# S5's input products on stacked parts, the conv inputs staged by another engine, and gate slabs in runs of four

**Profiler page.** How to read it: one execution, slowest core, us unless ns; L and a number is a source line. 1 busy time by engine, 2 the same in 40 slices (tenths; PEclk the granted TensorE clock), 3 DMA queues, 4 the chain that set the end, 5 groups by cost and what they waited for, 6 DMA issues and landing times.

```text
span 1997.4 us, 37261 instructions
## 1 busy us (share of the span) xinstructions
PE 1916.8 (96%) x14666; PEld 1757.9 (88%) x14666; DVE 1152.7 (58%) x1573; ACT 818.3 (41%) x1107; POOL 392.5 (20%) x431
## 2 busy tenths in 40 slices
PE   4999999999999999899999899999999999999995
PEld 2878888888888999889999889999988899999995
DVE  4456666665554777867669666555854233433444
ACT  3423323322222544354444454776753233323342
POOL 1000000000000666656685470000100000000000
PEclk9999999999999999999999999999999999999998
DMA  9999999999998444333443445444448867777443
GB/s 388 375 391 358 354 355 351 360 347 344 351 359 346 140 141 131 117 118 125 149 128 109 140 132 163 164 161 163 149 169 317 291 257 269 267 287 256 163 149 125
DMA packets 132064, 472.51 MB, mean 237 GB/s; under 512 B 15424, under 2 KB 18432, under 8 KB 131920
## 3 DMA queue, kind: packets, MB, share of 16 engines
q1 hardware_dynamic: 125712, 448.38, 62.4%
q0 software_dynamic: 4480, 16.01, 2.2%
q10 hardware_dynamic: 1728, 6.07, 0.8%
HBM read 461.68 MB, written 8.72 MB: 236 GB/s over the span
## 4 chain that ended last, share of the span: by engine, by line
PE 85%; POOL 4%; issue 3%; DMA 3%; DVE 3%; ACT 1%; SPq 0%; POOLq 0%; DVEq 0%; ACTq 0%
PE m L428 18%; PE m L430 17%; PE m L429 17%; PE m L499 7%; PE m L501 7%; PE m L500 7%; PE aux L453 5%; DMA ada<-in_ada 3%; PE aux L602 2%; PE aux L570 1%; PE m L485 1%; PE aux L540 1%; PE m L486 1%; PE m L487 1%; POOL s_tmpp L1427 1%
## 5 line engine op out<-in xcount | busy, mean ns | idle before, releaser
L428 PE MATMUL m<-h_hi,w_hi 128*128 128x320 f32 x2560 | 805.2, 315 | 15.0 <-issue 12.4
L430 PE MATMUL m<-h_hi,w_lo 128*128 128x320 f32 x2560 | 792.7, 310 | 0.0
L429 PE MATMUL m<-h_lo,w_hi 128*128 128x320 f32 x2560 | 792.4, 310 | 0.0
L950 DVE TENSOR_TENSOR w_lo<-w_raw,w_hi 128x1024 fp32r<-128x1024 f32 x325 | 420.7, 1310 | 487.4 <-ACT w_hi L634 486.1
L634 ACT ACTIVATE w_hi<-w_raw 128x1024 fp32r<-128x1024 f32 x325 | 339.9, 1055 | 519.7 <-PE m L430 493.6
L428 PEld LDWEIGHTS m<-h_hi,w_hi 128*128 128x128 f32 x2560 | 482.1, 188 | 48.2 <-issue 40.3
L429 PEld LDWEIGHTS m<-h_lo,w_hi 128*128 128x128 f32 x2560 | 482.4, 188 | 0.8
L430 PEld LDWEIGHTS m<-h_hi,w_lo 128*128 128x128 f32 x2560 | 482.2, 188 | 0.0
L649 ACT ACTIVATE w_hi<-w_raw 128x1024 fp32r<-128x1024 f32 x131 | 138.6, 1059 | 359.8 <-PE m L501 326.9
L499 PE MATMUL m<-h_hi,w_hi 128*128 128x320 f32 x896 | 282.5, 315 | 0.0
L501 PE MATMUL m<-h_hi,w_lo 128*128 128x320 f32 x896 | 276.9, 309 | 0.0
(11 more groups left out here) (257 smaller groups left out, 1880.4 us busy)
## 6 DMA issues: line engine op xcount, KB each, us to landing
w_raw<-in_w SPq DMA_DIRECT2D x456, 512.0 KB, 4.6
ada<-in_ada SPq DMA_DIRECT2D x288, 512.0 KB, 6.5
gate_ring<-in_ada SPq DMA_DIRECT2D x96, 512.0 KB, 5.7
x_head<-in_x ACTq DMA_DIRECT2D x8, 640.0 KB, 12.6
x<-in_x POOLq DMA_DIRECT2D x8, 640.0 KB, 5.8
out_y<-x SPq DMA_DIRECT2D x6, 640.0 KB, 3.5
part_b<-b_x POOLq DMA_DIRECT2D x8, 344.0 KB, 6.5
pad_b<-part_b POOLq DMA_DIRECT2D x4, 688.0 KB, 5.7
```

The source lines that it names most:

```text
L428: mm(out, w_hi, hi[:, k, :], start=k == 0, stop=False)
L429: mm(out, w_hi, lo[:, k, :], start=False, stop=False)
L430: last = mm(out, w_lo, hi[:, k, :], start=False, stop=k == nk - 1)
L950: tt(W_LO[:, c % RING], RAW[:, c % RING].rearrange("p (k n) -> p k n", k=2), W_HI[:, c % RING].bitcast(F32), SUB).then_inc(w_lo_done, 1)
```

**Old kernel.**

| what | value |
|---|---|
| median of three runs | 1999.16 us (1997.81 to 2000.6) |
| the profiled execution: time, span | 1998.96 us, 1997.4 us |
| busy: TensorE, VectorE, ScalarE, GpSimd | 1916.8, 1152.7, 818.3, 392.5 us |
| S5 input matmuls (three lines) | 192, each of 32 rows by 328 columns |
| S5 output matmuls | 128 |
| gate matmuls | 768, 128 rows onto 32 outputs, 256 columns |
| weight slab, issue to landing (median) | 4.6 us |
| mean traffic | 237 GB/s |

**Reference program.**

```python
mod = c @ w_ada + b_ada;  shift, scale, gate = split(mod, 3)
h = rmsnorm(x) * (1 + scale) + shift
a_b, a_c, a_x, a_g, b_x, b_g, c_u, c_g = split_cols(h @ w_in)
conv_in = a_c * a_x                       # its last 2 rows are an output (the conv state)
out_a = a_b * causal_conv3(conv_in) * silu(a_g)
u = c_u in groups of 16 channels          # S5
bu = einsum('gpi,btgi->btgp', bb, u)      # complex bb: two real products
h_s5 = complex scan of bu;  y = einsum('gip,btgp->btgi', c, h_s5) + d * u
out_c = gelu(y) * sigmoid(gelu(y) @ w_glu + b_glu) * silu(c_g)
mixed = concat(out_a, out_b, out_c) @ w_out       # out_b: a gated recurrence
x = x + gate * mixed;  y = rmsnorm(x)
```

**Modification.**

- The S5 input product: the parts of `bb` and `u` are made early, written to DRAM, and read back so that 32 rows of each of four combinations lie over the 128 partitions (hi, hi, lo, lo of `bb` over hi, lo, hi, lo of `u`). One matmul over 128 rows replaces three over 32, and adds lo*lo.
- The copies of the last conv inputs move from GpSimd to ScalarE, ahead of the eviction of the third unit.
- Gate slabs have six places instead of four and are taken four at a time, behind every third or fourth slab.

```diff
+            def b_parts_out(i):
+                sp.wait_ge(bb_ready, i + 1)
+                for n, part in enumerate((BBH, BBL)):
+                    sp.dma_start(b_parts[i, n].rearrange("p c u n -> p c (u n)"), part[:].bitcast(F32)).then_inc(bb_out, 16)
+            def u_parts_out(u):
+                sp.wait_ge(uu_lo_done, u + 1)
+                for n, part in enumerate((UU_HI, UU_LO)):
+                    sp.dma_start(u_parts[u, n], part[:].bitcast(F32)).then_inc(u_out, 16)
+            def b_stack_in(u):
+                for n in range(4):
+                    for c in range(2):
+                        sp.dma_start(BS[32 * n:32 * n + 32, :, c, :].bitcast(F32), b_parts[u // 2, n // 2, :, c, u % 2].rearrange(
+                            "(j r) n -> r j n", r=32)).then_inc(stack_in, 16)
+            def u_stack_in(u):
+                sp.wait_ge(u_out, 32 * (u + 1))
+                for n in range(4):
+                    sp.dma_start(SS[32 * n:32 * n + 32].bitcast(F32), u_parts[u, n % 2].rearrange(
+                        "(j r) w -> r j w", r=32)).then_inc(stack_in, 16)
...
+            sp.wait_ge(part_out[0], 32)
+            sp.wait_ge(bb_out, 32 * 4)
+            b_stack_in(0)
+            for m in range(N_H, SLAB_B):
+                w_in(m)
+                u, c = divmod(m - N_H, SPG)
+                if m == N_H + 1:
+                    u_parts_out(0)
+                if m == N_H + 3:
+                    u_stack_in(0)
+                if u < N_A - 1 and c == 14:
+                    u_parts_out(u + 1)
+                if 0 < u < N_A and c == 1:
+                    sp.wait_ge(bu_done, 4 * u + 1)
+                    b_stack_in(u)
+                    u_stack_in(u)
...
             def s5_in_(u, j):
                 if j == 0:
-                    pe.wait_ge(bbu_ready, u + 1)
+                    pe.wait_ge(stack_in, 16 * 12 * (u + 1))
                 pe.wait_ge(bu_used, 4 * u + j + 1)
-                r = slice(32 * j, 32 * j + 32)
                 for n in range(2):
-                    out = A0[n][:, 0:SW]
-                    mm(out, BBU_HI[r, n, :], UU_HI[r, :], start=True, stop=False)
-                    mm(out, BBU_HI[r, n, :], UU_LO[r, :], start=False, stop=False)
-                    last = mm(out, BBU_LO[r, n, :], UU_HI[r, :], start=False, stop=True)
+                    last = mm(A0[n][:, 0:SW], BS[:, j, n, :], SS[:, j, :], start=True, stop=True)
                 last.then_inc(bu_done, 1)
...
                         if b == 0 and m == 2:
                             act.wait_ge(conva_done, h + 1)
+                            if h > 0:
+                                act.wait_ge(out_a, 16 * h)
+                            fn(STG_A[:, :, :, 0], PADA[:, :, TP:PA:DS + 2], ACT.Copy)
+                            fn(STG_A[:, :, :, 1], PADA[:, :, TP + 1:PA:DS + 2], ACT.Copy).then_inc(staged_a, 1)
                             act.wait_ge(staged_a, h + 1)
...
-                        if m == 2 and j == 3:
-                            wait(conva_done, h + 1)
-                            copy(STG_A[:, :, :, 0], PADA[:, :, TP:PA:DS + 2])
-                            copy(STG_A[:, :, :, 1], PADA[:, :, TP + 1:PA:DS + 2]).then_inc(staged_a, 1)
...
+            def gate_in(n):
+                if n >= 6:
+                    sp.wait_ge(gate_used, n - 5)
+                sp.dma_start(ADA2[n % 6][:], a["ada"][ADA_END[-1] + n]).then_inc(gate_landed[n % 6], 16)
...
+            for j in range(6):
+                for c in group_o(j):
+                    if SPG * j + c in gate_behind:
+                        n0 = gate_behind[SPG * j + c]
+                        for n in range(n0, n0 + 4):
+                            gate_slab(n)
```

More of the change, by code:

```diff
@@ L191, in build @@
         assert 2 * XW <= 512 + 384 and s + 6176 + 2 * XW <= WORDS
[L192 to L204, removed]
+        o_bbr = o_h + 20 * T + 3 * TW + 2 * SBW
+        BBR = at("s5_bb_raw", o_bbr, 2, TW)
+        BBH = at("s5_bb_hi", o_bbr + 2 * TW, 2, SBW, dt=F32R)
+        BBL = at("s5_bb_lo", o_bbr + 3 * TW + 2 * SBW, 2, SBW, dt=F32R)
+        SS = at("s5_u_stack", s, 4, SW, dt=F32R)
+        BS = at("s5_b_stack", s + 4 * SW, 4, 2, P, dt=F32R)
+        CC = at("s5_cc", s + 2336, 2, BLK, 32)
+        MASK = at("s5_mask", s + 2592, SW)
+        STEP = at("s5_step", s + 2920, SW)
+        COEF = at("s5_coef", s + 3248, SW)
+        TMPD = at("s5_tmpd", s + 3576, SW)
+        TMPP = at("s5_tmpp", s + 3904, SW)
+        HRI = [at("s5_h0_", s + 4232, 2, SW), at("s5_h1_", o_ct, 2, SW)]
+        UU_LO = at("s5_u_lo", o_cb, SW, dt=F32R)
+        assert 2 * SW <= KT * 32 and SW <= 384 and 4 * SW + 8 * P <= 2336
         o_s5 = o_b + NC_
         SG = at("silu_c", o_b, 8, SW)
-        UU_HI = at("s5_u_unit_hi", s + 5184, SW, dt=F32R)
+        UU_HI = at("s5_u_hi", s + 5216, SW, dt=F32R)
         TCOS = [at("cos0", o_s5, SW), at("cos1", o_s5 + SW, SW)]
-        TSIN = [at("sin0", o_s5 + 2 * SW, SW), at("sin1", s + 4856, SW)]
+        TSIN = [at("sin0", o_s5 + 2 * SW, SW), at("sin1", s + 4888, SW)]
         Q = [at("q0", o_s5 + 3 * SW, 2, SW), at("q1", o_s5 + 5 * SW, 2, SW)]
@@ L212, in build @@
         o_pad = (WORDS - 4 * PA) // 8 * 8
-        assert o_pad >= s + 5184 + SW
+        assert o_pad >= s + 5216 + SW
         PADA = at("pad_a", o_pad, BLK, PA)
@@ L228, in build @@
         TH = at("lru_t", s + 5856, 2, XW)
-        ADA2 = at("gate_ring", s, RING, 4, CW)
+        ADA2 = [at(f"gate{n}", off, 4, CW) for n, off in enumerate(
+            (s, s + SLAB, s + 2 * SLAB, s + 3 * SLAB, o_s5h0, o_act + 28 * T))]
         OT = at("out_tmp", s + 4096, BLK, T)
@@ L254, in build @@
         MS = M[:, :, TP:T].rearrange("p n (s w) -> p n s w", w=DS)
+        b_parts = nc.dram_tensor("b_parts", (4, 2, P, 2, 2, P), F32, kind="Internal").ap()
+        u_parts = nc.dram_tensor("u_parts", (8, 2, P, SW), F32, kind="Internal").ap()
         part_b = nc.dram_tensor("part_b", (4, P, BLK, XW), F32, kind="Internal").ap()
@@ L263, in build @@
         ada_landed = [sem(f"ada_landed{i}") for i in range(RING + 2)]
-        acc_clear, part_out, part_b_in, s5h0_in = map(sem, ["acc_clear", "part_out", "part_b_in", "s5h0_in"])
+        acc_clear, part_b_in, s5h0_in = map(sem, ["acc_clear", "part_b_in", "s5h0_in"])
+        part_out = [sem(f"part_out{i}") for i in range(4)]
         half_done, hda_free, hdv_free, mod_done, sp_in, sp_exp = map(
             sem, ["half_done", "hda_free", "hdv_free", "mod_done", "sp_in", "sp_exp"])
-        gate_landed = [sem(f"gate_landed{i}") for i in range(RING)]
+        gate_landed = [sem(f"gate_landed{i}") for i in range(RING + 2)]
         ada_used, gate_used = sem("ada_used"), sem("gate_used")
@@ L275, in build @@
         angle_done = sem("angle_done")
-        frac_done, table_done, coef_done, bbu_ready, cc_in, cc_ready = map(
-            sem, ["frac_done", "table_done", "coef_done", "bbu_ready", "cc_in", "cc_ready"])
+        frac_done, table_done, coef_done, cc_in, cc_ready = map(
+            sem, ["frac_done", "table_done", "coef_done", "cc_in", "cc_ready"])
         bu_done, bu_used, q_done, hs5_done, y_done, y_sum, staged_s, out_s = map(
@@ L281, in build @@
             sem, ["pada_ready", "conva_done", "ab_done", "ag_done", "out_a"])
-        bbu_hi_done, c_back, cb_in = map(sem, ["bbu_hi_done", "c_back", "cb_in"])
+        c_back, cb_in = map(sem, ["c_back", "cb_in"])
+        bb_sum, bb_hi_done, bb_out, uu_hi_done, uu_lo_done, u_out, stack_in = map(
+            sem, ["bb_sum", "bb_hi_done", "bb_out", "uu_hi_done", "uu_lo_done", "u_out", "stack_in"])
         silu_done, silu_a_done, silu_b_done = map(sem, ["silu_done", "silu_a_done", "silu_b_done"])
@@ L325, in w_slot @@
             return (n + 1) % 3 if n < N_H else n - N_H
+        gate_behind = {}
+        for p_, places in enumerate(((8, 11, 14, 18, 21, 24, 28, 31), range(3, 32, 4), range(3, 32, 4))):
+            for i, c in enumerate(places):
+                gate_behind[32 * p_ + c] = 32 * p_ + 4 * i
         FIN = [(0, 0, 2), (0, 2, 4)] + [(g, 0, 4) for g in range(1, 7)] + [(7, 0, 2), (7, 2, 4)]
@@ L352, in s5_batch @@
                 if i > 0:
-                    sp.wait_ge(bb_ready, i)
+                    sp.wait_ge(bb_sum, i)
                 for n in range(3):
@@ L371, in _ @@
                     s5_batch(n // HSL)
+                if n in (2 * HSL + 1, 3 * HSL + 1, 4 * HSL + 1, 5 * HSL + 1):
+                    b_parts_out(n // HSL - 2)
                 for q in pairs_after[n]:
@@ L377, in _ @@
                     w_in(n + 6)
-            with sp.Fori(N_H // RING, SLAB_O // RING + 2) as r:
+            sp.wait_ge(part_out[0], 32)
[14 more added lines that the diff above has]
+                    u_stack_in(u)
+            with sp.Fori(SLAB_B // RING, SLAB_O // RING + 2) as r:
                 for n in range(RING):
@@ L385, in _ @@
             sp.wait_ge(convb_staged, 4)
[L386 to L398, removed]
+            def gate_in(n):
+                if n >= 6:
```

(70 more changed lines are left out.)

**Outcome.** New time over old: 0.989, so faster.

The changed kernel takes 1976.15 us (median; 1973.32 to 1981.52) against 1998.53 us for the kernel before in the same session: a ratio of 0.989, 95% interval 0.9864 to 0.9915. It is faster, by 22 us where 48 were forecast. The profiled execution took 1973.32 us, with a span of 1971.6 us.

The account below looks back on a forecast made before the run. The prediction took TensorE's execution to set the time where S5 runs beside the projection. Its terms summed as 1999 - 31 (input steps) - 16 (staging) - 8 (gate slabs) + 7 (GpSimd's chain, head) = 1951 us, range 1937 to 1970.

Parts of the forecast that it names:

- the gain from moving the staging: S5 stage, idle stretches at 843 and 1112 us: staging on ScalarE ends its 10.66 us wait for GpSimd; 16 us gained.
- the loss to GpSimd's chain: Output product at slab 8 comes 2 us sooner, GpSimd's chain ends barely before; with head transfers some 7 us lost.
- The input step of S5 gives 31 us: S5 beside the projection: two 128-row matmuls replace six, no shape change; about 1.0 us less each, 31 us over 32 steps.
- Gate slabs in fours give 8 us: Gate slab runs: one shape change each way falls away, about 0.33 us for each of 24 runs, 8 us.
- the queue of transfers: Twelve small transfers a unit ahead of weight slabs stall TensorE 17 us in seven units: 2070 us; slower given 0.05.

**Why the prediction came out too low.**

The forecast was 1951 us; measured were 1976.15 us. The changed kernel is slower than the forecast mainly because the chain of S5 tiles through GpSimd sets the pace of the S5 stage once TensorE's input steps are short: with two of the six operations that GpSimd does on a tile left out, the changed kernel took 1949.63 us, 26.5 us less, and TensorE's waits for GpSimd were gone. That this lies near the forecast is chance, as that kernel leaves work out. Two terms of the forecast's sum failed: the gain from moving the staging, and the loss to GpSimd's chain. The steps, one by one:

- *The input step of S5 gives 31 us.* Right in kind and size for TensorE's own work. A step displaces the projection by 0.30 us in place of 1.29. Summed over the 32 steps, from start to start, with the entry to each and the first matmul behind it, what lies beyond the projection's usual 0.147 us a matmul went from 42 to 12 us: about 30 us less. The Trainium skill, TensorEngine Tiling (Array Packing), section Key Properties, says that a change of the tiling mode drains TensorE. The trace agrees: the 0.4 us beside the six matmuls of a step vanished when the new matmuls had the projection's shape.
- *Gate slabs in fours give 8 us.* Right: the last stage is 7.1 us shorter.
- *Moving the staging gives 16 us* (the copies of the last conv inputs, from GpSimd to ScalarE). This is the first step that failed. In the kernel before, the move alone gave 3.8 us (1994.6 us); taken back out of the changed kernel it cost 6.6 us (1982.73 us). The cause named was right: GpSimd waited for the convolution, ScalarE for GpSimd, TensorE for ScalarE. But that wait was also the time in which VectorE had the convolution's last piece to itself: 2.58 us with GpSimd standing still, 6.45 us with GpSimd at work. The low parts behind it came late instead, and with the move alone TensorE stood 3.77 us where it had stood 6.2.
- *GpSimd's chain and the head cost 7 us back.* This is the second step that failed, a term mis-sized. Its size is what is left when the measured gain (22.4 us by the medians, 25.6 by the two profiled executions) is taken from the 30, the 7 and the 3.8 to 6.6 us above: some 15 to 21 us. This remainder holds all that the stage lost, VectorE's load too; the head had almost no part in it, as the stage began only 0.3 us later than before. The forecast saw that the chain barely kept up: a tile takes GpSimd 12 us, and in the second unit of the changed kernel the result for a pair comes 25 us (722.9 to 748.1 us) after the product behind slab 1, about as long as TensorE now needs for the seven slabs between. 4.8 of these 25 us GpSimd spends waiting for VectorE's first tile. The forecast priced the chain as a wait at that one product. This wait did grow by 7.3 us (3.5 to 10.8 us), but the chain is a loop through all four engines and cost time elsewhere too: ScalarE waits for GpSimd's results and tables in the same queue as it makes the weights' high parts, VectorE's operations run longer beside GpSimd, and TensorE's clock fell behind six of its eight waits of more than 2 us. Of the 30 us, TensorE's waits in the stage took back 8.2 (17.4 to 25.6 us) and its output products, three of which ran at the slower clock, 2.6; and the 12.4 us of waits that were removed are within that sum, replaced by others.
- *The strongest way to the slow side was the queue of transfers.* It did not come: in the changed kernel TensorE has no wait for the stack or for a weight slab in the S5 stage. With both GpSimd's and VectorE's work shortened and every transfer of the stack in place the kernel took 1940.08 us, again with no wait of TensorE for S5 operands.

That the cause is the chain and not the place where TensorE waits for it is shown by the first output product of each unit moved one slab later: the wait fell from 10.8 to 1.4 us and the kernel took 1979.24 us, no less than before the move. VectorE's load in the convolution's units is the smaller part: without the two later taps the changed kernel took 1964.72 us, 11.4 us less.

Three things stay open. How much of the 26.5 us is GpSimd's own length and how much is VectorE running freer beside it was not separated; VectorE's last three pieces of the convolution became 1.3 to 1.9 us shorter each when GpSimd's work was cut, and VectorE's part of the chain that ended last, 17 us in the stage before and 130 in the changed kernel, was then 97. GpSimd's work was not cut in the kernel before, where its tiles were on the chain that ended last as well (72 us of it, 80 in the changed kernel), so how much of the 26.5 us the change itself brought about is not shown. And the four runs of the changed kernel spread over 8 us where those before spread over 3; the granted clock falls with the time (0.988 in the short runs, 0.985 in the longest), but only one of the runs has a trace, and it is the shortest.

**What to carry to other kernels.**

When the engine that bounds a stage is made quicker by nearly 4 us in a unit of 64, lay the unit's length beside the longest chain through every other engine before adding up the gain: here that chain had no room left, and over a third of what the quicker steps gave (about 11 of 30 us) went back into waits and the slow clock behind some of them. A wait that is taken off one engine is only a gain if nobody used the pause; look at what the neighbours did in it. And when a late result is met at one place, moving that place proves little; shorten the work that makes the result, by leaving part of it out, and see whether the time follows.

**What the hardware showed that was not expected.**

VectorE's operations with both inputs in SBUF mostly take two to four times as long while GpSimd works: 0.42 and 1.12 us for the same 128x256 product, 0.22 and 0.92 us for the 128x64 one. Its products that take one input from PSUM took 0.49 us either way (128x328, at 723.68 us with GpSimd idle and at 826.43 us beside it). The Trainium skill, SBUF — State Buffer, section Who interferes with whom, says that VectorE and GpSimd share a port pair, and that a VectorE operation with two SBUF inputs contends with a GpSimd operation that reads there, while one with at most one SBUF input, outside the modes that use both ports, does not. The traces agree for the products of both kinds; which of the two engines held the other in a given place they do not show. An operation with one SBUF input, the piece's first tap, went from 0.42 to 1.11 us as well; in which mode it ran these runs do not show.

A pause can cost TensorE more than itself, and not every time. Behind the 2.79 us that it waits up to 840.56 us, its matmuls start 0.27 us apart up to 843.4 us, where 0.147 us is usual; the granted clock there is 0.50, the lower of its two levels, 1.2 GHz in place of 2.4. Of the eight waits of more than 2 us in the S5 stage six were followed by a granted clock of 0.50 to 0.69. Behind the other two it was 1.00, and these were no shorter: 2.25 us up to 881.98 us, where 2.25 us up to 1140.79 us was followed by 0.50, and 2.80 us up to 1100.75 us. The timeline of TensorE in the changed kernel:

```profile
840.56 0.63 PE L489 MATMUL m<-h_hi,w_hi 128*128 128x320 f32 x1 [2.79 <-DVE w_lo L1026]
840.99 0.47 PE L490 MATMUL m<-h_lo,w_hi 128*128 128x320 f32 x1
841.26 0.47 PE L491 MATMUL m<-h_hi,w_lo 128*128 128x320 f32 x1
841.52 0.47 PE L489 MATMUL m<-h_hi,w_hi 128*128 128x320 f32 x1
```
